# First mixer's way out: out-projection products with the state space output ahead of a compact hyena norm, and three changes of other stages

### Which function is being tuned?

```python
p_l = modulate(rmsnorm(h_lat, norm1), sh1_l, sc1_l) @ w_in        # latents; the same for the context: p_c
z, xs, b, c, dt_f, dt_b = ssd_inputs(p, conv_w, conv_b, dt_bias)  # dt = softplus(dt_raw + dt_bias)
y_l, _, _ = ssd_bidir(xs_l, b_l, c_l, dtf_l, dtb_l, a_f, a_b, s_f, s_b)
o_ssd_l = group_rmsnorm((y_l + xs_l * d_skip) * silu(z_l), ssd_norm, 4)     # 4 groups of 256 channels

u = dwconv_centred(p_l[..., OFF_HY:], short_w, short_b)
v, x1, x2 = split(u, 3)
z = x1 * long_conv_bidir(v, filters[0])
z = long_conv_bidir(z, filters[1])                                # in column order
o_hy_l = group_rmsnorm(x2 * z, hy_norm, 16)                       # 16 heads of 64 channels

h_lat = h_lat + g1_l * (concatenate([o_ssd_l, o_hy_l]) @ w_out)

# peer: per token and head 16 of 16384 experts, by two top-16 of 128 keys; gate = softmax(scores)
act = gelu(f_l @ u_tab[idx]) * gate
h_lat = h_lat + g2_l * (act @ v_tab[idx])
# two blocks of attention and feed-forward follow; the last attention takes
# lam = exp(sum(lq1 * lk1)) - exp(sum(lq2 * lk2)) + lambda_init
```

### What was edited?

- dt is projected ahead of the convolutions (`wdt` has buffers of its own), and its softplus is made after the second and the fourth of the sixteen convolution steps. Eight rows of the modulation (`step(40 + j)`) move ahead of the loop.
- The stage of the state space norm is gone. Its mean squares are made in 4 rows of one bank during hyena's projections (squares by ScalarE, eight products that write only 4 partitions, one reciprocal of 4x512), four products send the inverse back to 128 partitions, and VectorE scales `z3` between its convolutions. The loads of the transform tables move to the eleventh projection.
- The stage of the hyena norm is gone in the same way (16 rows, one reciprocal of 16x512). The out-projection takes the first half of six tiles (with `z3`) before and between the products of this norm, and then the six second halves (with `x2`) and the last two tiles.
- In the routing VectorE makes every `o2`; of the first 96 `o1`, GpSimd makes 42 by one operation with two scalars (equal, times the gate), ScalarE 42, and VectorE with GpSimd 12.
- In the last mixer the affine step comes ahead of the lambda chain.

```diff
@@ tensor_inproj
+    pe.wait_ge(k.G.at("lo", "wdt"))
+    for s, (a, b) in enumerate(SEG2):
+        bank = B.take(("wdt", s))
+        pe.wait_ge(B.free(("wdt", s)))
+        for q in range(8):
+            i = trio(e, bank[0:32, 0:b - a], [w[:, 32 * q:32 * q + 32] for w in k.wdt], k.fx(q, s), q == 0, q == 7)
...
     for j in range(16):
         project(k, pe, ("win", 8 + j), k.fx, SEG2 if j < 12 else SEG1)
+        if j == 0:
+            bank = B.take("dtT")
...
-    project(k, pe, ("wdt",), k.fx, SEG2, M=32)
...
@@ vector_inproj
     for j in range(8):
         step(16 + j)
+        step(40 + j)
...
+    dt_in()
     for j in range(16):
...
+        if j == 1:
+            dt_one()
+        if j == 3:
+            dt_two()
         step(24 + j)
-    for j in range(40, 48):
-        step(j)
...
@@ tensor_ssd, and alike on the other engines
-    everyone(k, pe, "ssd2")
-    tensor_norms(k, pe, "ssdn", 4, 2, lambda n: k.xlflat[:, 512 * n:512 * n + 512], S["m256"])
-    P.name("end", "ssd")
@@ tensor_hyena
-    everyone(k, pe, "ssd")
     for j in range(24):
         project(k, pe, ("win", 24 + j), k.fx, SEG1)
+        if j == 2:
+            tensor_means(k, pe, "ssdn", 8, lambda i: k.zsq[i], lambda i: k.vec["z256"][:, 3 - i // 2:7 - i // 2], 4)
+        if j == 7:
+            for g in range(4):
+                tensor_back(k, pe, "ssdn", g, k.sq["ident"][0:4, g:g + 1].to_broadcast([4, 128]), k.zr[0:4, :])
...
-    tensor_norms(k, pe, "hyn", 8, 1, lambda n: k.eo[:, 512 * n:512 * n + 512], k.sq["m64"])
@@ vector_hyena, in the loop of the 24 projections
+        if j == 3:
+            vector_means(k, dv, "ssdn", 8, 4, k.zr)
+        if j == 5:
+            vector_inverse(k, dv, "ssdn", 4, k.zr)
+        if 8 <= j < 12:
...
-    vector_norms(k, dv, "hyn", 8, k.KK, finish)
@@ scalar_hyena
+        if j < 2:
+            for z in range(4 * j, 4 * j + 4):
+                e.square(k.zsq[z], k.z3[:, z, :]).then_inc(*A.up("ssdn", "sq", z))
+        if j == 4:
+            scalar_means(k, ac, "ssdn", 4, k.zr)
@@ tensor_out
-    everyone(k, pe, "hyena")
...
+    half(0, 0)
+    half(1, 0)
+    tensor_means(k, pe, "hyn", 8, lambda m: k.x1[:, m, :], lambda m: k.vec["z64"][:, 14 - 2 * m:30 - 2 * m], 16, (6, 7))
+    half(2, 0)
+    for j in range(4):
+        if j:
+            half(2 + j, 0)
+        for m in (2 * j, 2 * j + 1):
+            tensor_back(k, pe, "hyn", m, k.KK[0:16, 512 + 128 * m:640 + 128 * m], k.KK[0:16, 0:512], (6, 7))
+    for j in range(6):
+        half(j, 1)
+    for j in (6, 7):
+        half(j, 0)
+        half(j, 1)
@@ own_o1 (own_o2 is gone)
-    return "scalar" if 13 * u % 32 < 13 else "pool"
-    return "pool" if u < 96 and 13 * u % 32 < 11 else "vector"
+    return "pool" if u % 8 == 7 else "scalar" if u % 2 else "fused" if u % 16 else "scalar"
@@ pool_route
-        if own_o2(u) == "pool":
+        if own_o1(u) == "fused":
...
-                e.tensor_scalar(k.o2[n][:, 128 * i:128 * i + 128], S["iota"], k.EG[1][:, q:q + 1], None, ALU.is_equal).then_inc(*G.up())
+                e.tensor_scalar(k.o1[n][:, 128 * i:128 * i + 128], S["iota"], k.EG[0][:, q:q + 1], k.EG[2][:, q:q + 1], ALU.is_equal,
+                                ALU.mult).then_inc(*G.up("o1", u, i))
@@ vector_odd, and alike in scalar_odd
     everyone(k, dv, "ff0")
+    vector_affine(k, dv, "od", SEG2, f.aff, f.fh, f.fl)
...
-    vector_affine(k, dv, "od", SEG2, f.aff, f.fh, f.fl)
```

More of the change, by code:

```diff
@@ L317, in lay_inproj @@
     k.mrow = m.take("mrow", 2048)
+    k.wdt = [m.rounded("wdt", 256) for _ in range(2)]
     m.at = at_small
@@ L323, in lay_inproj @@
     sm = k.small
-    k.dtp = [sm[:, 192 * i:192 * i + 192] for i in range(8)]
-    k.dt, k.a = v3(k.dtp[5], 32), v3(k.dtp[6], 32)
+    k.dtT = Btok[0:32, 0:768]
+    k.dtp = [Btok[:, 768 + 192 * i:960 + 192 * i] for i in range(8)]
+    k.dt1, k.a1 = sm[:, 1024:1216], sm[:, 1216:1408]
+    k.dt, k.a = v3(k.dt1, 32), v3(k.a1, 32)
     k.inputs1 = ((0, 512, k.f3, k.gain_l, k.fh, k.fl), (512, 768, k.c3, k.gain_c, k.ch, k.cl))
@@ L364, in turned @@
         i.then_inc(*P.up("xT", j))
+    pe.wait_ge(k.G.at("lo", "wdt"))
[4 more added lines that the diff above has]
+            i = trio(e, bank[0:32, 0:b - a], [w[:, 32 * q:32 * q + 32] for w in k.wdt], k.fx(q, s), q == 0, q == 7)
+        i.then_inc(*P.up("wdt", s))
     for j in range(16):
         project(k, pe, ("win", 8 + j), k.fx, SEG2 if j < 12 else SEG1)
+        if j == 0:
+            bank = B.take("dtT")
+            pe.wait_ge(V.at("dtin", 1), B.free("dtT"))
+            for q in range(6):
+                i = turn_in(k, e, bank[:, 32 * q:32 * q + 32], k.dtT[:, 128 * q:128 * q + 128])
+            i.then_inc(*P.up("dtT"))
         if 0 < j < 13:
             turned(j - 1)
-    project(k, pe, ("wdt",), k.fx, SEG2, M=32)
[L371 to L375, removed]
     P.name("end", "inproj")
@@ L424, in turned, with dt_in, dt_one, dt_two @@
         B.over(("xT", j), V.now())
+    def dt_in():
+        for s, (a, b) in enumerate(SEG2):
+            dv.wait_ge(P.at("wdt", s))
+            e.tensor_scalar(k.dtT[:, a:b], B.of(("wdt", s))[0:32, 0:b - a], k.vec["dtb"][0:32, :], None, ALU.add).then_inc(*V.up("dtin", s))
+            B.over(("wdt", s), V.now())
+    def dt_one():
+        x, ex, s, q, p, dt, a, AA = k.dtp
+        dv.wait_ge(P.at("dtT"))
+        e.tensor_copy(x, B.of("dtT")[:, 0:192]).then_inc(*V.up())
+        B.over("dtT", V.now())
+        dv.wait_ge(V.now())
+        e.scalar_tensor_tensor(out=ex, in0=x, scalar=-1.0, in1=x, op0=ALU.mult, op1=ALU.max).then_inc(*V.up("dtabs"))
+    def dt_two():
+        x, ex, s, q, p, _, _, AA = k.dtp
+        dt, a = k.dt1, k.a1
+        dv.wait_ge(A.at("dtexp"))
+        e.tensor_scalar(s, ex, 2.0, None, ALU.add).then_inc(*V.up())
+        dv.wait_ge(V.now())
+        e.reciprocal(s, s).then_inc(*V.up())
+        dv.wait_ge(V.now())
+        e.tensor_tensor(s, s, ex, ALU.mult).then_inc(*V.up())
+        dv.wait_ge(V.now())
+        e.tensor_tensor(q, s, s, ALU.mult).then_inc(*V.up())
+        dv.wait_ge(V.now())
+        e.tensor_scalar(p, q, 1.0 / 17, None, ALU.mult).then_inc(*V.up())
+        for n in (15, 13, 11, 9, 7, 5, 3):
+            dv.wait_ge(V.now())
+            e.scalar_tensor_tensor(out=p, in0=p, scalar=1.0 / n, in1=q, op0=ALU.add, op1=ALU.mult).then_inc(*V.up())
+        dv.wait_ge(V.now())
+        e.scalar_tensor_tensor(out=p, in0=p, scalar=1.0, in1=s, op0=ALU.add, op1=ALU.mult).then_inc(*V.up())
+        e.tensor_scalar(x, x, 0.0, None, ALU.max).then_inc(*V.up())
+        dv.wait_ge(V.now())
+        e.scalar_tensor_tensor(out=dt, in0=p, scalar=2.0, in1=x, op0=ALU.mult, op1=ALU.add).then_inc(*V.up())
+        dv.wait_ge(A.at("alog"))
+        AA = AA[:, 0:32]
+        e.tensor_scalar(AA, AA, -1.0, None, ALU.mult).then_inc(*V.up())
+        dv.wait_ge(V.now())
+        e.tensor_tensor(v3(a, 32), v3(dt, 32), bc(AA, 1, [128, 6, 32]), ALU.mult).then_inc(*V.up("dt"))
+    dt_in()
     for j in range(16):
@@ L439, in vector_inproj @@
             turned(j - 1)
+        if j == 1:
+            dt_one()
+        if j == 3:
+            dt_two()
         step(24 + j)
-    for j in range(40, 48):
-        step(j)
     dv.wait_ge(V.now())
     e.tensor_tensor(m[:, 16:48, 0], m[:, 16:48, 0], k.vec["bmod"][:, 16:48], ALU.add).then_inc(*V.up("mod1"))
[L446 to L479, removed]
+    V.name("end", "inproj")
 def scalar_inproj(k, ac):
@@ L517, in scalar_inproj @@
         raw, acc, si = k.raws[j % 2], k.accs[j % 2], k.sil[j % 2]
+        if j == 0:
+            ac.wait_ge(k.R.at("wdt"))
+            e.copy(k.wdt[0], k.R.of("wdt")).then_inc(*A.up("hi", "wdt"))
         W.hi(ac, ("win", 8 + j))
+        if j == 3:
+            x, ex, s, q, p, dt, a, AA = k.dtp
+            ac.wait_ge(V.at("dtabs"))
+            e.activation(ex, ex, AF.Exp, scale=-1.0).then_inc(*A.up("dtexp"))
+            e.activation(AA[:, 0:32], k.row["alog"], AF.Exp).then_inc(*A.up("alog"))
         for s, (off, n) in enumerate(((2, 512), (518, 256))[:2 if j < 12 else 1]):
@@ L533, in scalar_inproj @@
             e.activation(si[:, 512:768], acc[:, 512:768], AF.Silu).then_inc(*A.up("silu1", j))
[L534 to L538, removed]
     A.name("end", "inproj")
@@ L550, in pool_inproj @@
     for j in range(1, 24):
+        if j == 8:
+            po.wait_ge(k.A.at("hi", "wdt"))
+            e.tensor_tensor(k.wdt[1], k.R.of("wdt"), k.wdt[0].bitcast(F), ALU.subtract).then_inc(*G.up("lo", "wdt"))
+            k.R.over("wdt", G.now())
         W.lo(po, ("win", j))
-    W.lo(po, ("wdt",))
     G.name("end", "inproj")
@@ L706, in vector_ssd @@
     V.name("end", "ssd2")
[L707 to L715, removed]
 def scalar_ssd(k, ac):
@@ L735, in scalar_ssd @@
     A.name("end", "ssd2")
-    everyone(k, ac, "ssd2")
-    scalar_norms(k, ac, "ssdn", 4, 2, lambda n: k.z3[:, n, :], lambda n: k.xlflat[:, 512 * n:512 * n + 512], k.BTflat)
-    A.name("end", "ssd")
 def pool_ssd(k, po):
@@ L766, in pool_ssd @@
     G.name("end", "ssd2")
```

(120 more changed lines are left out.)

### What did one profiled run look like?

The page is one execution under the profiler, slowest core; times in us unless marked ns, Lnnn a source line. Parts: engine busy times, 40 slices in busy tenths (PEclk is TensorE's granted clock), DMA queues, the critical chain, the costliest instruction groups (busy, mean ns, idle before and its releaser), DMA issues.

```text
span 4991.5 us, 51556 instructions
## 1 busy us (share of the span) xinstructions
PE 4475.2 (90%) x20670; PEld 3489.7 (70%) x20670; DVE 2688.9 (54%) x4674; ACT 1512.0 (30%) x2539; POOL 1759.2 (35%) x937
## 2 busy tenths in 40 slices
PE   7966988787568999999999989988899979998998
PEld 4755845356567888888888856666788857765886
DVE  3875745348897677665444434563443450384334
ACT  3211211023763223223222233443322222353322
POOL 2243433024874444444444422001332215203442
PEclk9987999898789999999999989979899989998999
DMA  5310200121236554455443210001121211101331
GB/s 204 101 68 31 94 21 26 59 69 55 102 135 215 177 170 162 162 177 172 165 148 127 98 41 17 14 1 38 57 70 60 68 34 59 39 1 55 94 98 50
DMA packets 170618, 440.79 MB, mean 88 GB/s; under 512 B 12203, under 2 KB 78955, under 8 KB 167436
## 3 DMA queue, kind: packets, MB, share of 16 engines
q1 hardware_dynamic: 168060, 422.61, 25.2%
q0 software_dynamic: 2320, 14.88, 0.8%
HBM read 401.79 MB, written 35.65 MB: 88 GB/s over the span
## 4 chain that ended last, share of the span: by engine, by line
PE 60%; DVE 7%; ACT 2%; issue 1%; DMA 0%; POOL 0%; DVEq 0%; ACTq 0%; POOLq 0%
PE psum L254 17%; PE psum L255 17%; PE psum L256 17%; PE psum L260 7%; DVE st L2146 2%; PE psum L281 1%; DVE Pd L2172 1%; DVE X L1819 0%; ACT P L2217 0%; DVE ffl L1759 0%; DVE Pe L2170 0%; DVE rstd L1799 0%; DVE X L1822 0%; DVE st L2153 0%; DVE efl L2189 0%
## 5 line engine op out<-in xcount | busy, mean ns | idle before, releaser
L244 POOL TENSOR_TENSOR pair<-raw_ring,pair 128x1024 fp32r<-128x1024 f32 (+1 forms) x503 | 1243.7, 2486 | 2026.5 <-ACT pair L236 2026.4
L236 ACT CAST pair<-raw_ring 128x1024 fp32r<-128x1024 f32 (+1 forms) x503 | 510.2, 1044 | 366.1 <-PE psum L256 316.9
L254 PE MATMUL psum<-pfh,pair 128*128 128x512 f32 x1152 | 451.7, 392 | 27.1 <-POOL pair L244 26.1
L1612 DVE SCALAR_TENSOR_TENSOR h<-psum,mods,h 128x512 f32<-128x512 f32 x512 | 370.9, 748 | 162.4 <-PE psum L256 160.4
L255 PE MATMUL psum<-pfl,pair 128*128 128x512 f32 x1152 | 449.7, 390 | 0.0
L256 PE MATMUL psum<-pfh,pair 128*128 128x512 f32 x1152 | 449.5, 390 | 0.0
L254 PE MATMUL psum<-ffh,pair 128*128 128x512 f32 (+1 forms) x1056 | 377.3, 357 | 45.7 <-DVE ffl L1759 45.7
L254 PE MATMUL psum<-Ah,pair 128*128 128x512 f32 x1024 | 400.8, 391 | 10.2 <-DVE h L1612 4.9
L255 PE MATMUL psum<-Al,pair 128*128 128x512 f32 x1024 | 400.2, 391 | 0.0
L256 PE MATMUL psum<-Ah,pair 128*128 128x512 f32 x1024 | 400.0, 391 | 0.0
L255 PE MATMUL psum<-ffl,pair 128*128 128x512 f32 (+1 forms) x1056 | 377.7, 358 | 0.0
(11 more groups left out here) (519 smaller groups left out, 9282.7 us busy)
## 6 DMA issues: line engine op xcount, KB each, us to landing
raw_ring<-wmod SPq DMA_DIRECT2D x144, 512.0 KB, 5.2
raw_ring<-peeru SPq DMA_DIRECT2D x128, 512.0 KB, 4.2
raw_ring<-peerv SPq DMA_DIRECT2D x128, 512.0 KB, 4.9
gates<-stage SPq DMA_DIRECT2D x16, 2048.0 KB, 6.3
Gb<-gates SPq DMA_DIRECT2D x32, 1024.0 KB, 9.2
raw_ring<-win SPq DMA_DIRECT2D x48, 512.0 KB, 4.4
raw_ring<-wgate SPq DMA_DIRECT2D x44, 512.0 KB, 3.5
raw_ring<-wup SPq DMA_DIRECT2D x44, 512.0 KB, 3.6
```

Source lines behind the costliest of these rows:

```text
L236: ac.e.copy(self.pair(t)[0], k.R.of(t)).then_inc(*k.A.up("hi", t))
L244: po.e.tensor_tensor(lo, k.R.of(t), hi.bitcast(F), ALU.subtract).then_inc(*k.G.up("lo", t))
L254: e.matmul(out, w[0], x[0], start=first, stop=False, skip_group_check=True)
L1612: e.scalar_tensor_tensor(out=h[:, j, :], in0=B.of(("down", gi, j)), scalar=m[:, 40 + j, 0:1], in1=h[:, j, :], op0=ALU.mult, op1=ALU.add).t ...
```

### How fast was the old version?

| | |
|---|---|
| time, median of 3 | 4994.3 us (4994.08 to 5000.94) |
| profiled execution: its time, its span | 4993.35 us, 4991.5 us |
| TensorE products busy | 4475.2 us, 90% of the span |
| VectorE busy | 2688.9 us, 54% |
| GpSimd busy | 1759.2 us, 35% |
| ScalarE busy | 1512.0 us, 30% |
| granted TensorE clock, mean | 0.94 of full speed |
| chain of waits that ended last | TensorE 60%, VectorE 7%, ScalarE 2% |

### What was predicted before the run?

The prediction took TensorE to set the end almost everywhere (60% of the chain of waits), with the change acting where it idles. 12 + 30 + 35 + 10 + 1 = 88 us off gave 4906 us, 8 in 10 between 4885 and 4932 us.

### What happened to the run time?

Change in run time: -1.5%.

| | before | after |
|---|---|---|
| time, median | 4994.4 us (4 runs) | 4918.4 us (4 runs, 4915.9 to 4921.1) |
| span of the profiled execution | 4991.5 us | 4914.3 us |
| TensorE products busy | 4475.2 us | 4477.4 us |
| mean granted clock | 0.94 | 0.952 |

The ratio is 0.9848, 95% interval 0.9833 to 0.9864: 76 us faster, 1.5%. TensorE works as long as before (4475.2 and 4477.4 us); it idles less. Busy time by stretch of the changed kernel, with the columns of the earlier trace rows: the end of the in-projection, hyena's projections from their first product on, the way out from the last inverse product on, and the spread of the first 96 tiles.

The account below looks back on a forecast made before the run.

Parts of the forecast that it names:

- The way out: Hyena norm: six out-projection halves, 42 us, fill TensorE's idle 37 of 45.80 us; 35 us off.
- the norm's own sixteen products: Hyena norm: sixteen compact norm products on TensorE add about 10 us.
- The state space norm: Last transposes to first hyena product, 36.60 us: the new order puts that product first; 30 us off.
- twelve small products at 0.6 us: State space norm: eight products for the means and four back stay on TensorE, 7 us.
- The end of the in-projection: End of the in-projection: eight modulation rows and dt move into the earlier loop; 12 us off the path.
- VectorE had slack in the convolution loop: Earlier loop of the in-projection: VectorE has slack for most of it, so the moved work fits.
- The spread: Spread of the gates, 220 us for 96 tiles: GpSimd swaps multiplications for scalar operations, VectorE loses about 15 us; 10 us off.
- the price of the single one: Spread: GpSimd's two-scalar operation costs the same as the one-scalar operation, 1.058 us.
- feared twice that: Spread: fused GpSimd operation costs twice the single one, spread bound 367 us, time 5063 us; slower had 0.02.
- The lambda chain: Last mixer: the change to its lambda chain gives 1 us.

### Why the prediction came out as it did

The kernel became 76 us faster, from 4994.4 to 4918.4 us (ratio 0.9848, 0.9833 to 0.9864), where 88 us were forecast. The main cause is that TensorE no longer waits for two group norms. In the trace before it waited 25.4 us in front of hyena's first projection and 33.23 us in front of the out-projection. The second wait ended with VectorE's norm of full 128x512 tiles. The first ended with a weight tile that GpSimd split only when that norm was through. In the trace after both waits are gone, and the two stretches together are 56.6 us shorter. Each was put back alone. With the way out as before, its stretch grew by 33.5 us and the kernel took 4957.3 us. With the state space norm as a stage of its own again, but a weight tile ready that the old kernel still had to split, its stretch grew by 17.7 us and the kernel took 4948.8 us. What these times rose beyond their stretches lies mostly in later, unchanged stages.

**The way out: forecast 35 us, got 32.2 us. Right in its mechanism.** The forecast let six halves of the out-projection, about 7 us each, which need only the state space output, fill TensorE's wait for hyena's norm. They do. Its mis-sized term is the norm's own sixteen products: they took 15.0 us, and not 10. The runs sharpen the reason. The stretch from the last inverse product to the chosen gates took 341.1 us with neither part of the change, 320.4 us with the compact norm alone, 300.0 us with the halves ahead of a full norm, and 307.6 us with both, 7.6 us more. The two parts are stand-ins, not a sum: once the halves cover VectorE's 33 us of reciprocals, making the norm compact buys nothing and costs TensorE its products back. The whole time did not show these 7.6 us: 4918.1 us without the compact norm, 4918.4 and 4922.0 us in two measurements with it. The compact norm alone left a wait of 4.81 us, after which eight products back took 13.48 us at a granted clock of 0.52.

**The state space norm: forecast 30 us, got 24.4 us. The price of a small product was mis-sized.** The forecast put hyena's first projection where TensorE had waited, and charged twelve small products at 0.6 us, 7 us. None of the rows that it read gives that price. It is near the 592 ns that the trace before shows for one instruction:

```profile
L260 PE MATMUL psum<-hx,raw_ring 128*128 128x512 f32 x80 | 35.1, 592 | 0.0
```

A float32 product is two such instructions, and they overlap. The pace is what counts: 16 instructions in 7.03 us, one half of the out-projection, are eight products, 0.88 us each. The Trainium skill (FP8 and Floating Point Precision, TensorE Precision Notes) says that true FP32 takes four passes through the array; the trace agrees roughly, as a single pass of 512 columns in the weights' products starts every 0.23 us. Writing only 4 partitions, or reading only 4, made a product no cheaper: the eight for the means took 7.0 us and the four back 3.7 us, 10.7 us together. Of the 5.6 us that were missing this is 3.7; for the rest no cause was found.

**The end of the in-projection: forecast 12 us, got -1.5 us. Wrong.** The step that failed is that VectorE had slack in the convolution loop, into which dt and eight rows of the modulation moved. It had next to none. Two stretches of the loop in the kernel before (window, length, busy of TensorE, its weight loads, VectorE, ScalarE, GpSimd, clock, DMA, GB/s), and VectorE at the loop's start:

```profile
150.00:200.00 50.00, 46.08 (x270) 40.24 (x270) 45.90 (x70) 11.95 (x20) 12.17 (x5) 1.00 0.33 106
200.00:279.00 79.00, 70.14 (x373) 57.79 (x372) 73.03 (x104) 21.81 (x37) 17.74 (x8) 0.98 0.34 109
```

```profile
132.99 0.55 DVE L432 TENSOR_SCALAR acc<-raw,vecs 128x512 f32<-128x512 f32 x1 [19.37 <-ACT raw L521]
```

VectorE is busy for 118.9 of these 129 us. A step lasts 10.17 us, and VectorE waits 0.54 us of it for ScalarE, while ScalarE waits up to 7.6 us for VectorE. So VectorE sets the loop's pace, and what it gets on top lengthens the loop. The slack lay ahead of the loop, in the 19.37 us. Three amounts make up the loss. The first convolution starts at 144.1 instead of 133.0 us, mostly for the dt products that now stand in front of it (24 passes at 0.23 us and 24 shorter ones at 0.12 us, 8.4 us of TensorE). The loop then runs 153.2 instead of 143.6 us, as dt's arithmetic takes 8.4 us in one of its steps. Against that the end behind the loop is 19.2 us shorter. With the rows moved but dt left at the end, the first convolution started at 133.1 us and the first state space product at 288.0 us instead of 298.8 us: the rows, which fit into the wait ahead of the loop, were worth moving, dt was not. That kernel still took 4924.0 us, for later stages gave its lead back.

**The spread: forecast 10 us, got 6.8 us, and not in the way that was forecast.** At the forecast's prices GpSimd's 36 more one-hots cost 38 us and its 45 fewer multiplications save 53 us. Measured, its one-hots rose from 137.7 to 181.9 us and its multiplications fell from 93.2 to 50.8 us, so that its work grew by 1.8 us. What fell is its wait for VectorE's one-hots, from 47.6 to 37.8 us: VectorE had less to do (184.98 us for the first 96 tiles, before 197.73), and GpSimd takes over fewer tiles from it (34 instead of 79). Which of the two did it was not tried. GpSimd stays the limit, busy 200.53 of 215 us there. The forecast also took the fused operation at the price of the single one and feared twice that. The means, 1095 and 1058 ns, seem to bear out the first. The least and the median (least/median/most, ns) do not:

```profile
L1537 POOL TENSOR_SCALAR o<-squares,EG x132: 593/603/2936, 1219.9 to 1439.4; 128x128 f32<-128x128 f32 x132
L1551 POOL TENSOR_SCALAR o<-squares,EG,EG x168: 783/870/2992, 1166.6 to 1380.2; 128x128 f32<-128x128 f32 x168
```

The second scalar adds about a third to the least and more to the median, and the means come close only as both hold operations of up to 3 us. That was luck. TensorE's waits moved from GpSimd's single one-hots (the first line, before) to a spread of GpSimd's and VectorE's tiles:

```profile
PE psum L260 <- POOL o L1537: 75.5, 30, 5.9
PE psum L260 <- POOL o L1556: 37.2, 25, 6.5
PE psum L260 <- POOL o L1551: 23.4, 55, 1.4
PE psum L260 <- DVE o L1446: 21.8, 19, 1.8
```

No run took this part of the change back alone.

**The lambda chain: forecast 1 us, got 2.5 us** of TensorE's waits in front of the last mixer.

**Nothing was forecast for stages whose code stays; they gave 15 us.** Without them the kernel would have gained about 62 us, and 62 us is the least gain that the forecast range allowed. So that the time fell well into the range is luck: a term that the forecast did not have made up for part of what its other terms missed. Window attention is the largest share, 9.8 us, with the same instructions; TensorE's granted clock differs, and with it its busy time:

```profile
3214.30:3385.40 171.10, 154.59 (x710) 111.51 (x710) 104.08 (x361) 69.34 (x204) 0.00 (x0) 0.76 0.00 1
```

```profile
3153.30:3314.60 161.30, 144.55 (x711) 104.79 (x710) 104.01 (x361) 69.26 (x204) 0.00 (x0) 0.82 0.00 1
```

The first line is before, the second after, with the columns of the loop's rows above. Whether the change causes this stays open. The changed kernel showed 161.2 us again in a second execution. But five variants of it, which all reach this stage by the same code, show 161.2, 164.3, 164.3, 166.9 and 171.2 us, and what was put back in them does not explain the order.

### What carries over to other kernels?

When TensorE waits for a norm, look first for products that do not need it. Where they covered the norm's chain here, a cheaper norm added nothing, and the one that moved work onto TensorE cost 7.6 us of the stretch. Before work moves to an earlier stage, look at the engine's busy share and waits in that very place: VectorE waited 19.37 us ahead of the loop and had under a tenth of the loop itself to spare, so that the rows were free there and dt was not. A gain of ten microseconds in one stage is judged by that stage's own stretch, since later, unchanged stages moved the total by as much.

### What did the runs show of the hardware?

In window attention TensorE's clock goes back and forth between two levels. Five stretches of 4 us of the kernel before, with the same columns:

```profile
3214.30:3218.30 4.00, 4.00 (x25) 3.12 (x24) 1.78 (x6) 1.28 (x5) 0.00 (x0) 1.00 0.00 0
3218.30:3222.30 4.00, 2.49 (x15) 1.72 (x13) 3.24 (x11) 1.41 (x4) 0.00 (x0) 0.94 0.00 0
3222.30:3226.30 4.00, 3.86 (x12) 2.59 (x12) 2.67 (x9) 2.35 (x7) 0.00 (x0) 0.50 0.00 0
3230.30:3234.30 4.00, 4.00 (x17) 2.92 (x15) 1.71 (x7) 1.22 (x4) 0.00 (x0) 0.50 0.00 0
3242.30:3246.30 4.00, 2.64 (x15) 1.84 (x13) 2.82 (x9) 1.55 (x5) 0.00 (x0) 1.00 0.00 0
```

1.00 is the level of 2.4 GHz and 0.50 that of 1.2 GHz. The two stretches at the half level hold 12 and 17 instructions of TensorE in 3.86 and 4.00 us of work, the first one at the full level 25 in 4.00 us. The clock fell at the end of a stretch in which TensorE was busy 2.49 of 4.00 us. The changed kernel begins the stage alike: four microseconds behind its start TensorE is busy 2.50 of 4.00 us. There the clock stayed at the full level:

```profile
3157.30:3161.30 4.00, 2.50 (x15) 1.74 (x13) 3.23 (x11) 1.42 (x4) 0.00 (x0) 1.00 0.00 0
3161.30:3165.30 4.00, 3.78 (x24) 2.83 (x25) 2.68 (x9) 2.36 (x8) 0.00 (x0) 1.00 0.00 0
```

The Trainium skill (TensorE: Matmul & The Clock Gate, What's actually happening) says that the gate was seen at these two settings only, and that its watch on activity runs free of the kernel, so that the same kernel differs from run to run. The two levels agree with the rows above. That the same kernel differs is borne out by the feed-forward, 523.3 and 529.1 us in two executions of the changed kernel, and not by window attention, 161.3 and 161.2 us.

GpSimd's operations vary in length: the fused one-hot takes from 783 to 2992 ns, 870 ns in the median, in a stage where VectorE is busy 184.98 of 215 us. The Trainium skill (GPSIMD Engine Reference, Specifications) says that GpSimd shares its memory interfaces with VectorE and contends with some of its instructions; that VectorE's instructions did the stretching here was not tried.
